# Four accumulator banks per pair, a reordered last GLU tile, and a new order of seven products

## The edit

Each pair gets four PSUM quarters (c11, c12, c21, c22) in two double banks instead of three; results are added and scaled in place, and the convolution reads them in PSUM instead of an SBUF copy. The products run in the order 0, 2, 1, 6, 3, 4, 5. The last GLU tile runs by halves of its input channels: gate and value of the first half, then of the second. The blocks of quarter 2 and the first ones of quarter 3 are built beside it. The weight ring takes two of its places from the dense layers' buffers. Not shown: new places in SBUF, the order of ScalarE and VectorE in the first pair, and the first weight chunk of the down projection.

```diff
...
+    ORDER = (0, 2, 1, 6, 3, 4, 5)
...
+        EVAC = ("u2", "c22", "c21", "val", "c12", "gate")
...
+        def quarters(self, i):
+            gate_ps, val_ps = self.banks[i % 2]
+            return {"c11": gate_ps[:, 0:HALF], "c12": gate_ps[:, HALF:SEQ], "c21": val_ps[:, 0:HALF], "c22": val_ps[:, HALF:SEQ]}
...
-            n = SEVEN * i + k
-            bank = self.banks[i % 2][(0, 1, 2, 0, 1, 2, 1)[k]]
-            b = BLOCKS[k]
-            w = self.ring[n % 4]
+            n = SEVEN * i + POS[k]
+            place = ("c11", "c22", "c12", "c11", "c22", "c12", "c21")[k]
+            bank = self.quarters(i)[place]
+            begins = k in (0, 1, 2, 6)
             if first == 0:
                 pe.wait_ge(q_lo, n + 1)
-                if k < 3 and i > 1:
-                    pe.wait_ge(q_evac, 6 * (i - 2) + (2, 6, 6)[k])
-                elif k in (3, 4, 5):
-                    pe.wait_ge(q_snap, 3 * i + k - 2)
-                elif k == 6:
-                    pe.wait_ge(q_evac, 6 * i + 3)
+                if begins and i > 1:
+                    pe.wait_ge(q_conv, 2 * (i - 2) + (1 if place[1] == "2" else 2))
+                elif not begins:
+                    pe.wait_ge(q_snap, self.snapped(i, {3: "p1", 4: "u2", 5: "p5"}[k]))
...
         def first_pair_pe(self, pe):
-            for k in range(3):
-                self.after_rest(pe, 1, "all")
-                self.part_pe(pe, 0, k, 0, 2)
-                self.after_rest(pe, 2, BLOCKS[k])
-                self.part_pe(pe, 0, k, 2, 3)
-            for k in range(3):
-                self.after_rest(pe, 3, BLOCKS[k])
-                self.part_pe(pe, 0, k, 3, 4)
-            self.after_rest(pe, 4, "b21")
+            self.after_rest(pe, 1, "high")
+            self.part_pe(pe, 0, 0, 0, 2)
+            self.after_rest(pe, 2, "low")
+            self.part_pe(pe, 0, 0, 2, 3)
+            self.after_rest(pe, 3, "b11")
+            self.part_pe(pe, 0, 0, 3, 4)
+            self.part_pe(pe, 0, 2, 0, 3)
+            self.after_rest(pe, 3, "t1")
+            self.part_pe(pe, 0, 2, 3, 4)
+            self.part_pe(pe, 0, 1, 0, 3)
+            self.part_pe(pe, 0, 6, 0, 3)
+            self.after_rest(pe, 3, "t2")
+            self.part_pe(pe, 0, 1, 3, 4)
+            self.after_rest(pe, 3, "t4")
+            self.part_pe(pe, 0, 6, 3, 4)
+            self.after_rest(pe, 3, "b21")
             self.part_pe(pe, 0, 3)
             self.nm.sums_pe(pe)
-            self.after_rest(pe, 4, "t3")
+            self.after_rest(pe, 3, "t3")
             self.part_pe(pe, 0, 4)
             self.nm.wide_pe(pe)
-            self.after_rest(pe, 4, "b22")
+            self.after_rest(pe, 3, "b22")
             self.part_pe(pe, 0, 5)
-            self.after_rest(pe, 4, "t4")
-            self.part_pe(pe, 0, 6)
...
         def pair_act(self, act, i):
             n = SEVEN * i
-            self.snap_act(act, i, 0)
+            last = i == NP - 1
+            self.begin_act(act, i - 1, 0)
+            self.snap_act(act, i, "p1")
             self.w_hi_act(act, n + 4)
-            self.begin_act(act, i - 1, 0)
+            self.snap_act(act, i, "p5")
             self.w_hi_act(act, n + 5)
-            self.snap_act(act, i, 1)
-            self.begin_act(act, i - 1, 1)
-            self.snap_act(act, i, 2)
+            self.silu_act(act, i - 1)
             self.w_hi_act(act, n + 6)
-            if i == NP - 1:
+            self.snap_act(act, i, "u2")
+            if last:
                 self.h_hi_act(act, 0)
-            self.w_hi_act(act, n + 7)
-            self.silu_act(act, i - 1)
-            if i < NP - 1:
-                for k in range(8, 11):
-                    self.w_hi_act(act, n + k)
+                self.h_hi_act(act, 1)
+                self.chunk_hi(act, 0, 0)
+                self.h_hi_act(act, 2)
+                self.h_hi_act(act, 3)
+            else:
+                self.w_hi_act(act, n + 7)
+                self.w_hi_act(act, n + 8)
+            self.snap_act(act, i, "u3")
+            if not last:
+                self.w_hi_act(act, n + 9)
+                self.w_hi_act(act, n + 10)
+            self.begin_act(act, i, 1)
...
+        def before_last_act(self, act, final):
+            dn = self.dn
+            dn.take_hi(act, DT, final, 0, 0, 1)
+            self.w_hi_act(act, 0)
+            dn.take_hi(act, DT, final, 0, 1, 2)
+            dn.wait_unit(act, final - 1, 1)
+            for j, b in ((2, "b11"), (2, "b12"), (2, "b22"), (2, "b21"), (3, "b11"), (3, "b12")):
+                self.scale_act(act, j, b)
+            self.cast_act(act, 2, "low")
+            self.cast_act(act, 2, "high")
+            self.cast_act(act, 3, "b11")
+            dn.wait_unit(act, final, 0)
...
         def before_last_dve(self, dve):
-            self.sum_blocks(dve, 2, "t1")
-            self.sum_blocks(dve, 2, "t2")
-            self.rest_dve(dve, 2, "b11")
+            for j, t in ((2, "t1"), (2, "t2"), (2, "t4"), (2, "t3"), (3, "t1")):
+                self.sum_blocks(dve, j, t)
+            self.rest_dve(dve, 2, "low")
+            self.rest_dve(dve, 3, "b11")
+            self.rest_dve(dve, 2, "b21")
...
-                    out=here, in0=self.u[:, half, 0:SEQ - back],
+                    out=here, in0=self.banks[i % 2][half][:, 0:SEQ - back],
...
+        def evac_dve(self, dve, i, name):
+            at_ = self.quarters(i)
+            if name in ("val", "gate"):
+                dve.wait_ge(q_evac, 6 * i + self.EVAC.index(name))
+                here, kept = self.banks[i % 2][name == "val"][:, :], spread[:, :]
             else:
-                dve.wait_ge(q_used, SEVEN * i + 7)
-                ins = nc.vector.tensor_tensor(self.u[:, 1, 0:HALF], b, spread[:, 0:HALF], ALU.mult)
-            ins.then_inc(q_evac, 1)
+                if name == "u2":
+                    dve.wait_ge(q_snap, self.snapped(i, "p1"))
+                if name == "c22":
+                    dve.wait_ge(q_snap, self.snapped(i, "u3"))
+                dve.wait_ge(q_used, self.used(i, {"u2": 1, "c22": 4, "c21": 4, "c12": 5}[name]))
+                here = at_[{"u2": "c22"}.get(name, name)]
+                kept = self.kept[{"u2": "p1", "c22": "p5", "c21": "u3", "c12": "u2"}[name]]
+            nc.vector.tensor_tensor(here, here, kept, ALU.mult if kept.shape[-1] == SEQ else ALU.add).then_inc(q_evac, 1)
         def pair_dve(self, dve, i):
-            self.evac_dve(dve, i, 0)
+            last = i == NP - 1
+            self.evac_dve(dve, i - 1, "c12")
+            self.evac_dve(dve, i - 1, "gate")
+            self.conv_dve(dve, i - 1, 1)
             self.conv_dve(dve, i - 1, 0)
-            self.conv_dve(dve, i - 1, 1)
-            self.evac_dve(dve, i, 1)
-            self.evac_dve(dve, i, 2)
-            if i == NP - 1:
-                self.h_lo_dve(dve, 0)
+            self.evac_dve(dve, i, "u2")
             self.h_dve(dve, i - 1)
-            self.evac_dve(dve, i, 3)
-            self.evac_dve(dve, i, 4)
-            if i == NP - 1:
-                self.h_lo_dve(dve, 1)
-            self.evac_dve(dve, i, 5)
+            if last:
+                for m in range(3):
+                    self.h_lo_dve(dve, m)
+            self.evac_dve(dve, i, "c22")
+            self.evac_dve(dve, i, "c21")
+            self.evac_dve(dve, i, "val")
...
-                with pe.Fori(2, DT) as i:
+                with pe.Fori(2, DT - 1) as i:
                     for half in range(2):
                         for chunk in range(2):
                             unit_products(dn, pe, DT, a_hi, a_lo, i * 2 + (u_glu + half), half, chunk)
+                for chunk in range(2):
+                    for half in range(2):
+                        if chunk == 0:
+                            pe.wait_ge(unit_free, glu_end + half + 1)
+                        pe.wait_ge(w_lo_done, 2 * (glu_end + chunk) + half + 3)
+                        for k in range(KC * chunk, KC * chunk + KC):
+                            last = tile_products(dn, pe, DT, a_hi, a_lo, half, k, g_ready, half, dn.acc[half])
+                        last.then_inc(w_used, 1)
                 ffn1.products_pe(pe)
                 pe.wait_ge(unit_free, Dense.u + 1)
...
```

More of the change, by code:

```diff
@@ L2303, in __init__ @@
-            self.x_f32 = {(b, s): t[:, where[b] // 2, 1, :, :] for b in BLOCKS
-                          for s, (t, where) in enumerate(((self.early32, early_at), (late32, late_at)))}
+            self.late = at("x7_late", [P, 14, 2, HALF], A_AT, F32R)
+            self.late32 = at("x7_late_f32", [P, 14, 2, HALF], A_AT)
             self.scraps = {(0, "b12"): spread[:, 0:HALF], (1, "b12"): spread[:, 0:HALF], (2, "b12"): spread[:, 0:HALF],
-                           (2, "t2"): spread[:, HALF:SEQ], (3, "b12"): gate[:, 0:HALF], (3, "t2"): val[:, 0:HALF]}
@@ L2311, in __init__ @@
+            self.ring_hi = [slots[0][:, 0, :, :], dn.hi[:, 0, :, :], slots[1][:, 0, :, :], dn.hi[:, 1, :, :]]
```

(154 more changed lines are left out.)

282 lines of the change are left out of this document (123 added, 159 removed).

## The program it belongs to

```python
val, gate = jnp.split(y @ w_glu, 2, axis=-1)        # end of odd_mixer, added to x
...
def conv_ffn(xn, w_up, conv_w, conv_b, w_down):     # xn = rms_norm(x, f_norm_g)
    h = causal_dwconv(xn @ w_up, conv_w, conv_b)    # 1024 -> 5632 columns, 3 taps
    gate, val = jnp.split(h, 2, axis=-1)
    return (jax.nn.silu(gate) * val) @ w_down
```

## Baseline

| what | value |
|---|---|
| time, median of 3 | 2640.43 us |
| the profiled execution: time, span | 2638.92 us, 2637.2 us |
| busy share of the span: TensorE, VectorE, ScalarE, GpSimd | 96%, 56%, 38%, 45% |
| last GLU tile's second unit and what lies before, 1862 to 1901 us: TensorE busy | 39.00 of 39 us |
| first pair, 1901 to 1945 us: TensorE busy, granted clock | 31.85 of 44 us, 0.84 |
| pairs, 1945 to 2337 us: TensorE, VectorE, GpSimd busy | 383.76, 313.30, 372.48 of 392 us |
| start of the down projection, 2337 to 2375 us: TensorE busy | 32.63 of 38 us |

### One profiled run, no edit

One profiled execution on the slowest core, in us unless ns is written; L12 is line 12 of the kernel. 1 busy time (PEld: TensorE's weight loads), 2 busy tenths in 40 slices (PEclk: granted clock), 3 DMA queues, 4 the chain that ended last, 5 costly groups with the idle time before them and its releaser, 6 DMA issues.

```text
span 2637.2 us, 34160 instructions
## 1 busy us (share of the span) xinstructions
PE 2527.4 (96%) x13125; PEld 2100.3 (80%) x13125; DVE 1475.7 (56%) x1790; ACT 1002.0 (38%) x1584; POOL 1180.4 (45%) x966
## 2 busy tenths in 40 slices
PE   8999899999999999999999999999989999999997
PEld 6788788887788878888888889877767777778786
DVE  5442578786445464655654445724368788782223
ACT  5443345444333313343343344423244444451122
POOL 5322444453222235666652221112379999962221
PEclk9999999999999999999999999999999999999999
DMA  3111000000122112342331135621112222233222
GB/s 104 48 48 49 17 1 1 1 1 9 49 59 56 45 50 72 111 140 69 123 121 48 46 118 198 197 61 40 51 53 80 83 78 80 83 125 104 82 74 84
DMA packets 246610, 188.58 MB, mean 72 GB/s; under 512 B 24741, under 2 KB 228039, under 8 KB 244423
## 3 DMA queue, kind: packets, MB, share of 16 engines
q1 hardware_dynamic: 232263, 164.95, 20.5%
q10 hardware_dynamic: 14208, 21.76, 2.3%
HBM read 141.58 MB, written 40.89 MB: 69 GB/s over the span
## 4 chain that ended last, share of the span: by engine, by line
PE 52%; DVE 10%; issue 8%; POOL 3%; DMA 1%; ACT 1%; SPq 0%; POOLq 0%; DVEq 0%; ACTq 0%
PE acc_o L1715 27%; PE bank_b L2553 4%; PE acc_o L2488 4%; PE bank_a L2488 4%; PE bank_a L2553 3%; DVE gate L2816 3%; DVE val L2816 3%; PE acc_o L1972 2%; POOL dense_lo L197 2%; PE bank_a L3636 1%; PE bank_b L3659 1%; PE acc_o L2921 1%; DMA h_f<-hidden 1%; PE bank_b L3277 1%; PE bank_b L3282 1%
## 5 line engine op out<-in xcount | busy, mean ns | idle before, releaser
L197 POOL TENSOR_TENSOR dense_lo<-dense_raw,dense_hi 128x512 fp32r<-128x512 f32 x230 | 299.4, 1303 | 828.3 <-ACT dense_hi L190 826.9
L190 ACT CAST dense_hi<-dense_raw 128x512 fp32r<-128x512 f32 x230 | 134.2, 585 | 541.6 <-PE acc_o L1715 405.3
L1715 PE MATMUL acc_o<-a_hi,dense_hi 128*128 128x512 f32 x1040 | 325.6, 394 | 10.8 <-POOL dense_lo L197 8.4
L1715 PE MATMUL acc_o<-a_lo,dense_hi 128*128 128x512 f32 x1040 | 323.1, 392 | 0.0
L1715 PE MATMUL acc_o<-a_hi,dense_lo 128*128 128x512 f32 x1040 | 322.2, 391 | 0.0
L1715 PEld LDWEIGHTS acc_o<-a_hi,dense_hi 128*128 128x128 f32 x1040 | 194.0, 189 | 54.1 <-POOL dense_lo L197 8.7
L1715 PEld LDWEIGHTS acc_o<-a_hi,dense_lo 128*128 128x128 f32 x1040 | 197.0, 189 | 41.5
L1715 PEld LDWEIGHTS acc_o<-a_lo,dense_hi 128*128 128x128 f32 x1040 | 196.7, 189 | 41.5
L2194 DVE TENSOR_TENSOR acc_o<-acc_o,spread 128x1024 f32<-128x1024 f32 x44 | 54.2, 1232 | 155.5 <-PE acc_o L1715 149.5
L403 PE MATMUL main_ps<-rounded 128*128 128x256 f32 x896 | 128.1, 294 | 8.9 <-DVE rounded L298 8.9
L403 PEld LDWEIGHTS main_ps<-rounded 128*128 128x128 f32 x896 | 113.7, 190 | 27.4 <-DVE rounded L298 23.3
(11 more groups left out here) (532 smaller groups left out, 5713.9 us busy)
## 6 DMA issues: line engine op xcount, KB each, us to landing
dense_raw<-in_f_w_up SPq DMA_DIRECT2D x88, 256.0 KB, 3.0
w_raw<-in_f_w_up SPq DMA_DIRECT2D x77, 256.0 KB, 3.0
dense_raw<-in_f_w_down SPq DMA_DIRECT2D x72, 256.0 KB, 2.8
hidden<-val SPq DMA_DIRECT2D x22, 512.0 KB, 3.0
h_f<-hidden SPq DMA_DIRECT2D x22, 512.0 KB, 4.4
w_raw_e<-in_e_w_in SPq DMA_DIRECT2D x42, 256.0 KB, 2.9
s_states<-t_hx ACTq DMA_DIRECT2D x16, 512.0 KB, 3.0
g_in<-s_inputs SPq DMA_DIRECT2D x8, 1024.0 KB, 5.0
```

The costliest lines, as they stand in the source:

```text
L190: nc.scalar.copy(self.hi[:, par, 0:n, :], self.raw[:, par, 0:n, :]).then_inc(w_hi_done, 1)
L197: pool.tensor_tensor(self.lo[:, par, 0:n, :], self.raw[:, par, 0:n, :], self.hi[:, par, 0:n, :].bitcast(F32), op=ALU.subtract).then_inc(w_ ...
L1715: last = nc.tensor.matmul(acc[:, h * HALF:(h + 1) * HALF], w[:, chunk, j, :], x[:, k + j, h * HALF:(h + 1) * HALF], start=first, stop=final)
```

## A guess before measuring

TensorE was taken as the bound from the last GLU tile through the 22 pairs, with only its idle time to win. 2640.4 - 13 (21 pairs) - 15 (first pair) = 2612 us, range 2603 to 2627.

## On the chip

Run time went down by 1.5%.

The kernel after takes 2602.51 us (median of 4 runs, 2600.60 to 2604.17) against 2640.48 us beside it: ratio 0.9852, 95% interval 0.9838 to 0.9866, about 38 us. The profiled execution took 2604.17 us, with a span of 2602.4 us.

A forecast was written before the change was run, and what follows sets the result against it.

The forecast's parts named there:

- the two priced terms: Savings forecast in two stretches: about 13 us in the 21 pairs and 15 us in the first pair.
- The pairs: 21 pairs before the down projection: 413.3 us taken, 399.8 needed, so about 13 us come back with four banks per pair.
- the fourth product's bank and the next pair's start: Steady pair: fourth product reuses a bank; the next pair starts 0.44 us late, behind VectorE's copy of that bank.
- Convolution from PSUM: VectorE's passes in the pairs: 2265 ns from SBUF, 1282 from PSUM, 4 us per pair less; GpSimd should lose slow operations.
- The chain through SiLU to the weights: In each pair, the longer chain from product six through SiLU to the weights closes in about 17.5 us, under 19.
- The way to slower: SiLU ahead of a weight copy in ScalarE's queue: about 22 us a pair, about 2675 us; chance of slower 0.06.
- The first pair: First pair after the GLU: 42.7 us for 19 us of products, put at 28 us, so 15 saved.
- the products that need nothing of the last channel tile: First pair: with the third quarter ready beforehand, about 9.5 us of these cover the last tile's 7 us of preparation.
- The norm chain: First pair: the wait for the norm was to stay; no separate size given.
- The hand-over to the down projection I leave unchanged: Passage from the pairs to the down projection: no change made, no saving in the sum.
- a sum without the GLU: The sum 2640.4 - 13 - 15 = 2612 us has no term for the GLU stretch before the first pair.

## Looking back

### Why the two priced terms came out and the sum was 10 us short

The time fell by 38 us, to 2602.5 us; 2612 was predicted, and the range, 2603 to 2627, missed it by half a microsecond. The main cause of the gain is that TensorE lost its waits in the first pair (15.3 us) and in the 21 pairs behind it (13.5 us).

In the 21 pairs, the up projection's results stay in PSUM until the convolution has read them, and there are four quarters for them. With the convolution alone put back to an SBUF operand the kernel took 2628.4 us, 25.9 us more. That is no share of the gain: some 23 us of it lie in the pairs, which then took longer than in the kernel before (20.24 against 19.77 us each), so the new order needs the operand in PSUM to gain anything there. In the first pair, the input blocks are built beside the last GLU tile; with these alone moved behind the tile the kernel took 2615.0 us, 12.5 us more.

- **The pairs (13 us predicted, 13.5 measured): right in size.** Needed were 19.04 us a pair, and a steady pair had 19.77; after, TensorE was busy for 399.84 of 399.84 us. The picture of the wait was wrong in its details: it was named the fourth product's bank and the next pair's start, but the trace has the seventh product waiting, ahead of the next pair. It was also half of the story. In the kernel before, with VectorE's copy moved ahead so that nothing waited for it, the 21 pairs still took 413.6 us, and TensorE waited 0.43 us a pair for GpSimd. In the old order, freeing the bank alone could not have brought the 13 us; whether an operand in PSUM alone, without the fourth quarter, would have, no run shows.
- **Convolution from PSUM (2.27 to 1.28 us predicted): right, 1.27 to 1.28 measured.** In the pairs GpSimd's operations fell to 1.3 us, those beside gate times value aside. The Trainium skill, page "SBUF — State Buffer", section "Who interferes with whom", states that a VectorE instruction with two SBUF inputs contends with a GpSimd instruction that reads SBUF, and that with at most one SBUF input, outside the modes that use two ports, it does not. By that rule a PSUM operand frees both engines; the trace agrees, with 1.30 us for a GpSimd operation beside a pass from PSUM and 2.27 us beside one from SBUF. The chain through SiLU to the weights was put at 17.5 us; the rows show only that it stayed below the 19.04 us of a pair.
- **The way to slower (SiLU ahead of a weight copy, 22 us a pair, 2675 us): the mechanism is real, its condition was not met.** With the convolution put back to an SBUF operand, that loop closes in 20.24 us. Part of the 1.8 us between is GpSimd: its three operations in the loop took 4.4 us, all beside no convolution, not the 5.1 us that the mean of 1.7 gives. The 22 us had no sum behind them, so the rest stays open.
- **The first pair (28 us predicted, 27.4 measured): right in size, and in part by luck.** The 28 us were put and not added up. Of the products that need nothing of the last channel tile, 9.5 us were to run while that tile is prepared; TensorE ran 4.9 us, then waited 1.41 us for a block and later 1.36 for another. The norm chain was to stay, but its wait fell from 4.18 to 0.86 us. And the granted clock was 1.00 in the profiled execution; in two more kernels with the same code there it was 0.89 and 0.94, and the pair took 30.6 and 29.0 us. With the blocks moved behind the tile it took 37.5 us, with one wait of 9.7 us and a clock of 0.50 behind it. So the place of the blocks brings 7 to 10 of the 15.3 us, and the 5.2 us from the 42.7 of the kernel before to 37.5, which come with the new order of products, no run isolates.
- **"The hand-over to the down projection I leave unchanged", and a sum without the GLU: the step that failed.** Both stretches were put at nothing, and both became shorter. From the first matmul of the down projection to the end the time fell by 4.1 us: the wait of 1.6 us for a remainder of the hidden layer is gone, and the wait for the second weight chunk, 3.68 us before and 3.34 after, is no longer followed by a stretch at a mean clock of 0.60. The GLU fell by 6.5 us: before, TensorE waited there twice for 2.51 us for GpSimd, each time with a stretch at a mean clock of about 0.6 behind it. The early blocks had been treated as work at the last tile alone, though the change also splits their casts and remainders in the tiles before. Putting the casts and remainders back brought back 1.3 of the 5.0 us of waiting and no measurable time, so their place is not the main reason; shorter VectorE instructions, which hold up GpSimd less, would fit the rows, but no run isolates them, and none isolates what changed at the down projection. In the profiled executions 4.5 us of these gains are hidden by a late stretch ahead of the GLU, which varies from one execution to the next.

### What to carry to other kernels

Where VectorE and GpSimd work side by side on SBUF, count VectorE's instructions with two SBUF inputs; leaving one operand in PSUM shortened both engines' work here, and that can matter more than the bank it costs. When a gap is small and regular, look for a second loop of the same length before pricing its removal: cure one alone and the wait may only change its name. And let the sum cover every stretch that the diff reorders, also those in which it seems to move work only by a few instructions.

### What the runs showed of the hardware

The cost of contention falls on whoever comes second. In the kernel after, gate times value, begun 0.18 us ahead of a GpSimd operation, took its 1.22 us and the GpSimd operation 2.18; in the kernel before, the same product begun 0.08 us behind a GpSimd operation took 2.28 us, and the GpSimd operation 1.28. Where the two engines' queues alternate, as in the convolution from SBUF, both sides take 2.2 to 2.3 us in place of 1.3. The Trainium skill, page "SBUF — State Buffer", section "SBUF: two separate sides", calls the shared port pair an exclusive lock that whoever starts first has for the whole instruction; these durations agree.

The length of a TensorE wait did not settle the clock behind it: a wait of 2.51 us in the GLU was followed by some 4.3 us at a mean granted clock of 0.60, one of 3.68 us at the down projection by as much at 0.60, and one of 3.34 us at the same place in the kernel after by 1.00.
